# Expert values of a sparse-expert layer: weighted gates as stationary operand, value rows as moving operand

## The edit

The weighted gates become the stationary operand and the value rows move, 512 features at a time, so the sums are token-major. The sample tile has 64 tokens: its two halves of features go to columns 0 to 63 and 64 to 127 of one bank, one matmul each; the prompt tile has two 128-column matmuls into banks 0 and 1. Over the last four value steps all the sample matmuls come first, then the prompt's first half, then its second. The clearing of the banks, the transposes and the copies of the sums are gone, and the stage of the last norms as well: they run at the end of the expert stage, in the order of tiles 0, 2, 1, and tile 1 reads its sums from PSUM.

```diff
-            def value(i):
+            def value_ready(i):
                 pe.wait_ge(v_landed[i % NV], 16 * (i // NV + 1))
                 if i >= FIRST:
                     pe.wait_ge(scaled, i - FIRST + 1)
-                for c in range(KC):
-                    mm = pe.matmul(k.ps[:, c // 2, c % 2 * TD:(c % 2 + 1) * TD], vr[:, i % NV, c * P:(c + 1) * P],
-                                   S[:, i, :], start=False, stop=(i == STEPS - 1 and c % 2 == 1))
-                mm.then_inc(v_used, 1)
-
-            def clear_sums():
-                for b in range(4):
-                    pe.matmul(k.ps[:, b, 0:2 * TD], k.zeros[:, 0:P], k.zeros[:, 0:2 * TD], start=True, stop=False)
...
+            def value_of_prompt(i, part):
+                mm = pe.matmul(k.ps[:, part, :], S[:, i, 0:P], vr[:, i % NV, 512 * part:512 * part + 512],
+                               start=i == 0, stop=i == STEPS - 1)
+                if part == 1:
+                    mm.then_inc(v_used, 1)
+                elif i == STEPS - 1:
+                    mm.then_inc(summed, 1)
+
+            def value_of_samples(i):
+                for part in range(2):
+                    mm = pe.matmul(k.ps[64 * part:64 * part + 64, 2, :], S[:, i, P:TD],
+                                   vr[:, i % NV, 512 * part:512 * part + 512], start=i == 0, stop=i == STEPS - 1)
+                if i == STEPS - 1:
+                    mm.then_inc(summed, 1)
+
+            def value(i):
+                value_ready(i)
+                value_of_samples(i)
+                for part in range(2):
+                    value_of_prompt(i, part)
...
-            clear_sums()
             for n in range(STEPS - LAST_SPREAD):
                 step(LAST_SPREAD + n)
                 value(n)
-            for n in range(STEPS - LAST_SPREAD, STEPS):
+            for n in range(STEPS - LAST_SPREAD, STEPS - NV):
                 value(n)
-            turn_sums()
+            for n in range(STEPS - NV, STEPS):
+                value_ready(n)
+                value_of_samples(n)
+            for part in range(2):
+                for n in range(STEPS - NV, STEPS):
+                    value_of_prompt(n, part)
...
             if final is not None:
-                dve.wait_ge(rows_used, 2 * HK)
-                final.vector(dve, link, 0)
+                final.vector(dve, link, 0, acc, [(rows_used, 2 * HK), (rows_used, 2 * HK)])
+                final.vector(dve, link, 2, k.h[0:64, 2, :], [(last_taken, 1), (last_taken, 2)])
+                final.vector(dve, link, 1, sums, [(summed, 2), (v_used, STEPS)])
...
-            act.wait_ge(v_used, STEPS)
-            for b in range(4):
-                act.activation(sumT[:, 2 * b:2 * b + 2, :].rearrange("p a t -> p (a t)"), k.ps[:, b, 0:2 * TD],
-                               ACT.Copy).then_inc(sum_ready, 1)
...
+            act.wait_ge(summed, 1)
+            for part in range(2):
+                act.activation(k.h[0:64, 2, part * 512:(part + 1) * 512], k.ps[64 * part:64 * part + 64, 2, :],
+                               ACT.Copy).then_inc(last_taken, 1)
+            if final is not None:
+                final.scalar(act, 2)
+                final.scalar(act, 1)
+            else:
+                act.wait_ge(v_used, STEPS)
+                act.activation(k.h[:, 1, :], sums, ACT.Copy)
...
         rooms.close()
-        final.stage()
```

More of the change, by code:

```diff
@@ L812, in load, with due, vector @@
             sp.dma_start((self.gain, self.shift)[n], bass.AP(src.tensor, src.offset, [[0, P], [1, D]])).then_inc(self.k.final_landed, 16)
-    def vector(self, dve, link, i):
+    ORDER = (0, 2, 1)
+    def due(self, i):
+        return self.done + self.ORDER.index(i) + 1
+    def vector(self, dve, link, i, sums, ready):
         k, rows = self.k, TILES[i][1]
         x, stats, mv, rstd = k.x[0:rows, i, :], self.stats[0:rows, i], self.mv[0:rows, i], self.rstd[0:rows, i:i + 1]
[L817 to L820, removed]
+        for half, (sem, due) in enumerate(ready):
+            part = x[:, half * 512:(half + 1) * 512]
+            dve.wait_ge(sem, due)
+            link(dve.scalar_tensor_tensor(out=part, in0=part, scalar=ALPHA, in1=sums[:, half * 512:(half + 1) * 512],
+                                          op0=ALU.mult, op1=ALU.add))
+            link(dve.bn_stats(out=stats[:, half, :], in_=part))
         link(dve.bn_aggr(out=mv, in_=stats))
@@ L824, in vector @@
         dve.scalar_tensor_tensor(out=x, in0=x, scalar=mv[:, 0:1], in1=self.gain[0:rows], op0=ALU.subtract, op1=ALU.mult)
-        dve.wait_ge(k.final_root, self.done + i + 1)
+        dve.wait_ge(k.final_root, self.due(i))
         link(dve.reciprocal(rstd, rstd))
@@ L831, in scalar @@
         k, rows = self.k, TILES[i][1]
-        act.wait_ge(k.final_var, self.done + i + 1)
+        act.wait_ge(k.final_var, self.due(i))
         act.activation(self.rstd[0:rows, i:i + 1], self.rstd[0:rows, i:i + 1], ACT.Sqrt).then_inc(k.final_root, 1)
@@ L836, in store @@
         k, rows = self.k, TILES[i][1]
-        sp.wait_ge(k.final_normed, self.done + i + 1)
+        sp.wait_ge(k.final_normed, self.due(i))
         sp.dma_start(self.y[i], k.x[0:rows, i, :]).then_inc(k.final_stored, 16)
[L840 to L861, removed]
 def attend_prompt(k, name, units, cols, scale, mask_scales, beside=None, room=None):
@@ L2500, in peer @@
         hotI = hf[:, 2 * D:3 * D].rearrange("p (a t n) -> p a t n", a=2, t=TG)
-        sumT = S[:, 0:KC, :]
+        sums = k.ps[:, 0:2, :].rearrange("p b n -> p (b n)")
         landed, sub_landed = k.sem(name + "_landed"), k.sem(name + "_sub_landed")
@@ L2515, in peer @@
         v_used = k.sem(name + "_v_used")
-        sum_ready, sum_turned = k.sem(name + "_sum_ready"), k.sem(name + "_sum_turned")
+        summed, last_taken = k.sem(name + "_summed"), k.sem(name + "_last_taken")
         rows_used, act_ready = k.sem(name + "_rows_used"), k.sem(name + "_act_ready")
@@ L2577, in _ @@
                 final.load(sp)
-                final.store(sp, 0)
+                for i in final.ORDER:
+                    final.store(sp, i)
+                sp.wait_ge(k.final_stored, 16 * len(TILES))
             if next_keys is not None:
```

## What the kernel has to compute

```python
g   = softmax(best)                                    # gates of the chosen experts
act = gelu(einsum('td,thkd->thk', tb, u[experts]))     # "u": expert keys
y   = einsum('thk,thkd->td', g * act, v[experts])      # "v": expert values
x   = layer_norm(ALPHA * x + y)
```

## The kernel as it stood

| what | value |
|---|---|
| time, median of 3 (lowest, highest) | 2753.98 us (2747.65, 2756.23) |
| profiled execution: its span | 2744.3 us |
| TensorE matmul busy | 2579.0 us, 94% of the span |
| VectorE, ScalarE, GpSimd busy | 52%, 12%, 23% |
| granted TensorE clock over the value steps | full (1.00) |
| DMA, 2400 to 2690 us | 400 to 410 GB/s, the engines' share at about 1.0 |
| DMA, 2690 to 2725 us | 200 GB/s, share 0.59 |
| clearing the four sum banks (L2951), second layer | from 2375.80, busy 2.85 us |
| value steps idle for a landing of value rows | 5.5 us and 4.9 us, first and second layer |
| transposes of the sums (L2959), first layer | 1562.99, for 2.46 us; next stage's matmuls from 1566.62 |
| first operation of the last norms (L817), second layer | 2729.31 |
| store of the sample tile issued (L838) | 2740.34 |

### Its profile

One profiled execution on the slowest core, in us unless ns is written; L12 is line 12 of the kernel. 1 busy time (PEld: TensorE's weight loads), 2 busy tenths in 40 slices (PEclk: granted clock), 3 DMA queues, 4 the chain that ended last, 5 costly groups with the idle time before them and its releaser, 6 DMA issues. The chain is left out here.

```text
span 2744.3 us, 40408 instructions
## 1 busy us (share of the span) xinstructions
PE 2579.0 (94%) x16081; PEld 2148.5 (78%) x16081; DVE 1428.6 (52%) x3384; ACT 341.4 (12%) x997; POOL 621.2 (23%) x619
## 2 busy tenths in 40 slices
PE   7889987798999999999999999989999999999997
PEld 5564463346499999999999866464999999999997
DVE  2430020122379979995555321223799799855553
ACT  2210120012011112110000010121111111100000
POOL 0005000000004424454333000000044244533330
PEclk9799999899999999999999999999999999999999
DMA  7789959996919989999999796949099899999995
GB/s 241 240 289 284 364 218 400 406 362 256 404 42 353 373 319 344 353 335 410 409 409 408 278 372 219 373 169 347 1 366 378 313 347 356 333 410 409 409 409 197
DMA packets 249128, 885.35 MB, mean 323 GB/s; under 512 B 27386, under 2 KB 34714, under 8 KB 238143
## 3 DMA queue, kind: packets, MB, share of 16 engines
q1 hardware_dynamic: 169374, 606.97, 59.2%
q0 software_dynamic: 79568, 275.81, 26.7%
HBM read 863.33 MB, written 109.08 MB: 354 GB/s over the span
## 5 line engine op out<-in xcount | busy, mean ns | idle before, releaser
L2919 PE MATMUL ps<-xT,front 128*128 128x192 f32 x4096 | 685.8, 326 | 3.2 <-DMA front<-in_peer_uT 3.2
L2919 PEld LDWEIGHTS ps<-xT,front 128*128 128x128 f32 x4096 | 663.2, 190 | 7.4 <-DMA front<-in_peer_uT 6.1
L2945 PE MATMUL ps<-p0e_S,p_qT 128*128 128x192 f32 x2048 | 336.8, 327 | 5.5 <-DMA p_qT<-in_peer_v 5.5
L2945 PE MATMUL ps<-p1e_S,p_qT 128*128 128x192 f32 x2048 | 336.9, 327 | 4.9 <-DMA p_qT<-in_peer_v 4.9
L2945 PEld LDWEIGHTS ps<-p0e_S,p_qT 128*128 128x128 f32 x2048 | 332.4, 190 | 9.6 <-DMA p_qT<-in_peer_v 9.3
L2945 PEld LDWEIGHTS ps<-p1e_S,p_qT 128*128 128x128 f32 x2048 | 332.5, 190 | 9.0 <-DMA p_qT<-in_peer_v 9.0
L2695 DVE CUSTOM_DVE_ANT_0 front<-front,x_tok 128x1024 f32<-128x1024 f32 x256 | 309.8, 1218 | 8.1 <-DMA front<-in_peer_u,p0e_expert 2.7
L2596 POOL DMA_INDIRECT front<-in_peer_u,p0e_expert x128 | 154.0, 1203 | 383.6 <-DVE p0e_dots L2695 200.3
L2596 POOL DMA_INDIRECT front<-in_peer_u,p1e_expert x128 | 153.9, 1202 | 379.2 <-DVE p1e_dots L2695 199.7
L2706 DVE SCALAR_TENSOR_TENSOR h_tok<-front,p0e_dots,h_tok 128x1024 f32<-128x1024 f32 x127 | 163.1, 1284 | 141.8 <-DMA front<-in_peer_v,p0e_expert 141.0
L2706 DVE SCALAR_TENSOR_TENSOR h_tok<-front,p1e_dots,h_tok 128x1024 f32<-128x1024 f32 x127 | 163.2, 1285 | 141.5 <-DMA front<-in_peer_v,p1e_expert 140.6
(11 more groups left out here) (474 smaller groups left out, 2840.0 us busy)
## 6 DMA issues: line engine op xcount, KB each, us to landing
front<-in_peer_uT SPq DMA_DIRECT2D x256, 512.0 KB, 7.0
p_qT<-in_peer_v SPq DMA_DIRECT2D x256, 512.0 KB, 7.3
out_swa_sample<-in_cache_swa_w SPq DMA_DIRECT2D x32, 2040.0 KB, 22.7
e_ring<-in_mla_pages SPq DMA_DIRECT2D x84, 272.0 KB, 4.8
e_ring<-in_swa_kT SPq DMA_DIRECT2D x16, 1024.0 KB, 9.4
e_arena<-in_swa_v SPq DMA_DIRECT2D x16, 1024.0 KB, 14.1
out_swa_sample<-in_cache_swa_w SPq DMA_DIRECT2D x8, 2016.0 KB, 30.6
e_ring<-in_attn_w_in SPq DMA_DIRECT2D x6, 2048.0 KB, 36.3
```

Of the source, the lines that this page charges most:

```text
L2919: mm = pe.matmul(k.ps[:, SB[i % len(SB)], 0:TD], ur[:, i % NU, c, :], k.xT[:, c, D0:T], start=(c == 0), stop=(c == KC - 1))
L2945: mm = pe.matmul(k.ps[:, c // 2, c % 2 * TD:(c % 2 + 1) * TD], vr[:, i % NV, c * P:(c + 1) * P], S[:, i, :], start=False, stop=(i == STEPS ...
```

## Timing with the edit

Change in run time: +1.9%.

| | before | after |
|---|---|---|
| time, median | 2752.96 us (5 runs) | 2802.68 us (5 runs, 2800.51 to 2816.08) |
| ratio to before, 95% interval | | 1.0192 (1.0174 to 1.0210) |
| span of the profiled execution | 2744.3 us | 2814.3 us |
| TensorE matmul busy | 2579.0 us | 2657.3 us |

The change made the kernel about 50 us slower. So the stages are compared one by one, not by the spans.

The account below looks back on a forecast made before the run. The prediction took TensorE to bound the value steps and summed 2754 + 62 (width switches) - 8 (longer passes) - 5 (bank clearing) - 3 (copies, transposes) - 6 (end) - 4 (value-row waits) = 2790 us, range 2760 to 2818.

Parts of the forecast that it names:

- TensorE bounds the value steps: Value steps: TensorE sets their time, 2,048 records in 336.9 us with 4.9 us idle, 2.63 us a step.
- as many columns stream as before: Value step: 16 x 192 becomes four full passes and two sample slots of 512, 3,072 columns either way.
- 0.04 us saved: Value step: longer passes may save some 0.03 us a step, 8 us in all.
- two 64-column matmuls run side by side: Sample matmuls of a value step: two run at once, so the samples take two slots of 512.
- the switch of column width: Twice in each value step: late starts and weights loaded in the open, 0.25 us a step, 62 us over 248 steps.
- the 128-column weights: Full pass after a sample pair: its weights were assumed to add the same 0.05 us.
- The bank clearing that is gone: Clearing the banks leaves TensorE's path: about 2.7 us a layer, 5 in all.
- The next stage's matmuls: First layer's end: copies and transposes leave TensorE's path, about 2.6 us, taken as 3 in the sum.
- The end after the last value matmul: Kernel's end: about 6 us less, as the sample norm starts under the prompt matmuls and one stage boundary goes.
- Value rows that land in time: Value steps: slower steps let rows land earlier, worth up to 5 of 10 us idle, 4 in the sum.
- The way to the other side: Value steps: weights load ahead behind 512-column passes whatever the width, switches cost nothing, about 2732 us; faster given 0.1.

## Afterwards

### Why the prediction was right in its mechanism and short in one size

The main cause: the new value step goes from full 128-column matmuls to pairs of 64-column matmuls and back, and TensorE loses about 0.34 us in each such round. (A pass is the streaming of one record, two to a float32 matmul; a slot is the 0.43 us in which a pass of 512 columns follows the one ahead.) With all value matmuls 64 columns wide, the same sums in the same order, the kernel took 2737.3 us instead of 2802.7; with one block of eight split into halves, the kernel before took 2825.0 us instead of 2755.2.

- That TensorE bounds the value steps, and that as many columns stream as before (sixteen passes of 192, six slots of 512), held. Without a switch a step took 2.57 us, against 2.61 before: 0.04 us saved, where 0.03 was forecast, though without a row to show it.
- That two 64-column matmuls run side by side held: a pair of passes took one slot of 0.43 us.
- The step that was mis-sized is the switch of column width, put at 0.25 us a step and 62 us in all. It was 0.34 us: the pair of 64-column passes starts 0.09 us late (0.08 forecast), its first slot is 0.05 us longer (0.05), the full pass behind it starts 0.10 us late (0.07), and its first slot is 0.10 us longer, where the 128-column weights were assumed to cost no more than those of 64 columns. Over 248 steps (all but the last four of each layer) that is 84 us.
- What was to be gained beside it came near the forecast. The bank clearing that is gone took 2.7 us a layer, from its first matmul to the next key step (5 forecast for both). The next stage's matmuls begin 1.7 us after the first layer's last value matmul instead of 4.4, so 2.7 us (3). The end after the last value matmul is shorter by 5.8 us (6). In the second layer of the profiled execution 1.7 us went again: the granted clock stood at 0.50 for some three microseconds of the last key step (2420.0 to 2423.0 us), behind waits of 0.99 and 1.42 us.
- Value rows that land in time were put at 4 us. The waits for them fell from 10.4 us to 1.8 over both layers, so 9 us came back.

With the measured sizes the sum is 2753 + 84 - 10 - 5 - 3 - 6 - 9 = 2804 us, beside 2803 measured; executions of the changed kernel lie between 2800.5 and 2816.1 us, so the agreement to 1 us is partly luck. The switch was put 22 us too low, and the total only 13: the slower steps brought back 5 us more of waits than forecast, and the streaming saved 2 us more. The way to the other side, weights loaded ahead across the switch, did not happen (both first loads start with their own pass, at 2748.41 and 2749.42 us); the kernel in which the width never changes landed at 2737 us, where a switch without cost was put at 2732.

Each change of width has a price of its own here: the pass behind it starts 0.09 to 0.10 us later than in a run of one width. What TensorE does meanwhile is not shown, as the ends of matmuls in the trace are modelled.

### What to carry to other kernels

Count the changes of column width in the inner loop, not only the columns: a round from 128 to 64 columns and back cost 0.34 us here, 13% of a step whose streaming took 2.57 us, and about as much with the value rows stationary and 192 columns moving. Where a part must be 64 columns wide, try splitting the full matmuls into 64-column pairs too; here a pair took the same 0.43 us as a full pass, and 50 us lost became 18 us gained. Taking two steps at one width did not pay: with two buffers out of four held at a time, TensorE waited 27.5 us for value rows in one layer, and the kernel took 2834.5 us. More buffers were not tried.

### What the runs showed of the hardware

The first weights after a switch of column width were loaded in the open: the load starts with its own pass (2748.41 and 2749.42 us), and that pass's slot is 0.05 us longer for 64 columns and 0.10 us for 128. In a run of full passes of 512 columns the load starts with the pass ahead (2749.95 us for the pass of 2750.38), and nothing of it is seen between the passes: they follow each other in 0.43 us, 0.84 ns a column. Passes of 192 columns in the kernel before follow in 0.163 us, 0.85 ns a column.

The records of the loads last 0.14 us for 64 columns and 0.19 us for 128 on the mean (L2935 of the kernel with 64-column matmuls alone, L2934 of the changed kernel). Both are longer than the lengthening of the slots, 0.05 and 0.10 us, and they differ by the same 0.05 us. That the load is what lengthens the slot is a reading of these figures; no run varied it by itself.

Not tried: loading the gain and shift rows of the last norm ahead of the last value rows. VectorE waited for the shift row until 2796.57 us, and so began the sample norm at 2799.16 us, though the sample sums were copied at 2795.4 us.
